# A decoder layer with 32 experts: expert choice ahead of the softmax weights, and weights loaded in 32 KB runs

**Trace summary.** How to read it: one execution, slowest core, us unless ns; L and a number is a source line. 1 busy time by engine, 2 the same in 40 slices (tenths; PEclk the granted TensorE clock), 3 DMA queues, 4 the chain that set the end, 5 groups by cost and what they waited for, 6 DMA issues and landing times.

```text
span 1176.0 us, 13768 instructions
## 1 busy us (share of the span) xinstructions
PE 1131.6 (96%) x5821; PEld 554.2 (47%) x5821; DVE 344.1 (29%) x626; ACT 127.1 (11%) x227; POOL 20.6 (2%) x28
## 2 busy tenths in 40 slices
PE   5999999999999999999999999999999999999996
PEld 3868887454444444444444444444444444443442
DVE  4297963632212211212121222111211121121113
ACT  2113231130001000000000011000000100000001
POOL 0000500000000000000000000000000000000000
PEclk9999999989999999999999999999999999999999
DMA  9999686579899999999999999999999999999995
GB/s 344 387 351 343 242 327 245 213 311 412 344 422 429 427 427 427 429 429 429 429 429 430 428 429 428 429 429 428 428 428 429 428 429 429 429 428 428 427 420 212
DMA packets 59035, 461.87 MB, mean 393 GB/s; under 512 B 5870, under 2 KB 7918, under 8 KB 34042
## 3 DMA queue, kind: packets, MB, share of 16 engines
q1 hardware_dynamic: 55504, 458.24, 93.9%
q10 hardware_dynamic: 3498, 3.15, 0.9%
HBM read 460.33 MB, written 1.05 MB: 392 GB/s over the span
## 4 chain that ended last, share of the span: by engine, by line
PE 73%; DMA 24%; DVE 2%; ACT 0%; issue 0%; DVEq 0%; ACTq 0%
PE bank L1452 39%; DMA ring<-w_up 24%; PE bank L1438 8%; PE bank L1284 6%; PE bank L1478 4%; PE bank L1223 4%; PE bank L1383 2%; PE bank L1567 2%; PE bank L1369 2%; PE bank L1278 2%; PE bank L1472 1%; PE bank L1204 1%; PE bank L1459 1%; PE bank L1444 1%; DMA small<-c 0%; PE bank L1309 0%
## 5 line engine op out<-in xcount | busy, mean ns | idle before, releaser
L1452 PE MATMUL bank<-ring,feat_region 128*64 128x512 f32 x2944 | 650.1, 596 | 19.3 <-DMA ring<-w_up 19.3
L1452 PEld LDWEIGHTS bank<-ring,feat_region 128*64 128x64 f32 x2944 | 204.9, 137 | 439.5 <-issue 400.2
L1438 PEld LDWEIGHTS bank<-row_region,ln_tok 128*128 128x128 f32 x1024 | 118.3, 194 | 20.3 <-issue 19.4
L1438 PE MATMUL bank<-row_region,ln_tok 128*128 128x64 f32 x1024 | 122.8, 279 | 0.7 <-DVE row_region L979 0.7
L1036 DVE TENSOR_TENSOR gate_region<-bank,row_region 128x512 f32<-128x512 f32 x31 | 21.4, 691 | 249.4 <-PE bank L1452 249.4
L1014 DVE TENSOR_SCALAR gate_region<-bank 128x512 f32<-128x512 f32 x31 | 21.4, 691 | 205.2 <-PE bank L1459 205.2
L1026 DVE TENSOR_SCALAR acc_region<-bank 128x512 f32<-128x512 f32 x31 | 21.4, 691 | 178.1 <-PE bank L1459 178.1
L1284 PE MATMUL bank<-feat_region,ring 128*128 128x256 f32 x320 | 70.6, 380 | 0.0
L1478 PE MATMUL bank<-gate_region 64*128 64x512 f32 x264 | 65.9, 616 | 0.8 <-DVE gate_region L1059 0.8
L1284 PEld LDWEIGHTS bank<-feat_region,ring 128*128 128x128 f32 x320 | 60.3, 190 | 10.1 <-issue 2.2
L693 ACT ACTIVATE gate_region<-bank 128x256 f32<-128x256 f32 x31 | 11.9, 383 | 471.3 <-PE bank L1444 471.3
(11 more groups left out here) (240 smaller groups left out, 582.5 us busy)
## 6 DMA issues: line engine op xcount, KB each, us to landing
ring<-w_gate SPq DMA_DIRECT2D x62, 2048.0 KB, 28.3
ring<-w_down SPq DMA_DIRECT2D x62, 2048.0 KB, 33.6
ring<-w_up SPq DMA_DIRECT2D x60, 2048.0 KB, 32.2
ring<-w_ada SPq DMA_DIRECT2D x8, 2048.0 KB, 15.2
ring<-w_in SPq DMA_DIRECT2D x6, 2048.0 KB, 13.5
ring<-w_ada SPq DMA_DIRECT2D x16, 512.0 KB, 11.7
ring<-w_in SPq DMA_DIRECT2D x7, 1024.0 KB, 14.0
ring<-w_o SPq DMA_DIRECT2D x2, 2048.0 KB, 8.7
```

Source lines behind the costliest of these rows:

```text
L1438: last = nc.tensor.matmul(M_BANK[:, k * CAP:(k + 1) * CAP], u2[:, t, k * P:(k + 1) * P], pick_tok[:, b, t, :], start=t == 0, stop=t == NT - 1)
L1452: last = nc.tensor.matmul(dst[hf * CAP:(hf + 1) * CAP, :], lhs(k0 + k), tiles[k][:, hf * HALF:(hf + 1) * HALF], start=first and k == 0, st ...
```

**Old kernel.**

| | before |
|---|---|
| timed, median of three | 1178.19 us |
| profiled execution, time | 1177.92 us |
| profiled execution, span | 1176.0 us |
| TensorE busy | 1131.6 us (96%) |
| VectorE, ScalarE busy | 344.1 us (29%), 127.1 us (11%) |
| moved by DMA | 461.87 MB, of which 402.65 MB are expert weights (32 x 3 x 1024 x 1024 x 4 B) |
| chain that ended last | PE 73%, DMA 24% |
| gather of an expert's tokens (L1438, 32 products) on that chain | 5.44 us at 243.51 us, 3.71 us at 265.91 us |
| two units on TensorE (L1452, 32 products) on that chain | 8.14 us at 249.95 us, 7.02 us at 258.68 us |

**Task.**

```
logits = xt @ w_router + b_router                 # 256 x 32
top_val, top_idx = top_k(logits, 4)
probs = softmax(top_val)
# for each expert e, on the tokens that chose it:
g  = minimum(xb @ w_gate[e] + b_gate[e], 7)       # w_gate, w_up, w_down: 1024 x 1024 each
up = clip(xb @ w_up[e] + b_up[e], -7, 7)
h  = g * sigmoid(1.702 * g) * (up + 1)
y  = h @ w_down[e] + b_down[e]
# out = sum of probs * y over a token's experts; then
x  = layer_norm(alpha * x + (1 + gate2) * out, ln2_g, ln2_b)
```

**Modification.** The loop of six turns loads a whole matrix of 4 MB by one transfer, with 32 KB in one run per partition, into two neighbouring slots; it waits until both units there have been used. All turns now deal the rows of a matrix to partitions as eight neighbouring rows each; the first and the last turn still load by units. The columns of gate and up that make a half are now four of each eight, so TensorE streams these weights with a stride. Router weights, modulation rows and the normalised tokens are laid out to match.

The choice of experts is summed from the comparisons of the top indices, ahead of the softmax weights, and the counting of ranks waits for that alone. ScalarE makes its two copies of transposed tokens ahead of both exponentials. The idle products are placed anew.

```diff
+        def matrix_view(q):
+            s = RING[2 * (q % (SLOTS // 2))]
+            return ring[:, s * SLOT:(s + 2) * SLOT].rearrange("p (k n) -> p k n", k=KT)
+        def matrix_source(expert, which):
+            return expert_rows[which][bass.ds(expert * D, D), :].rearrange("(p k) n -> p k n", k=KT)
         def expert_source(expert, k):
-            rows = expert_rows[k // 2][bass.ds(expert * D + HALF * (k % 2), HALF), :]
-            return rows.rearrange("(p k) n -> p k n", k=4)
+            return matrix_source(expert, k // 2)[:, 4 * (k % 2):4 * (k % 2) + 4, :]
+        def half_cols(tile, hf):
+            return tile.rearrange("p (a k) -> p a k", k=KT)[:, :, 4 * hf:4 * hf + 4]
...
             with sp.Fori(1, TURNS - 1) as i:
-                for n in range(BODY * UNITS):
-                    load_unit(i, n)
+                for q in range(BODY * MATRICES):
+                    sp.wait_ge(pe_unit_used, i * (BODY * UNITS) + (2 * q + 1 - SLOTS + 1))
+                    sp.dma_start(matrix_view(q - 1), matrix_source(i * BODY + q // MATRICES, q % MATRICES)) \
+                      .then_inc(slot_landed[RING[2 * ((q - 1) % (SLOTS // 2))]], 16)
...
-            u2_t_half(1, 0)
-            top_exp(0)
-            u2_t_half(1, 1)
-            top_exp(1)
+            for b in range(2):
+                u2_t_half(1, b)
+            for t in range(NT):
+                top_exp(t)
...
                 step(nc.vector.max(top_v[:, t, :], logits), moe_chain)
-                step(nc.vector.tensor_scalar(top_n[:, t:t + 1], top_v[:, t, 0:1], -1.0, None, ALU.mult), top_ready)
                 step(nc.vector.max_index(top_i[:, t, :], top_v[:, t, :], logits), moe_chain)
...
+                step(nc.vector.tensor_reduce(chosen_f[:, t, :], terms[:, t].rearrange("p k e -> p e k"), AX.X, ALU.add),
+                     moe_chain)
+                step(nc.vector.tensor_copy(chosen[:, t, :], chosen_f[:, t, :]), chosen_ready)
+                step(nc.vector.tensor_scalar(top_n[:, t:t + 1], top_v[:, t, 0:1], -1.0, None, ALU.mult), top_ready)
+            dve.wait_ge(rank_done, 1)
+            step(nc.vector.scalar_tensor_tensor(out=rank1[:, :, 0:NE],
...
+            pick_expert(0, 0).then_inc(picked, 1)
             dve.wait_ge(top_exp_ready, NT)
...
             step(nc.vector.tensor_reduce(weight[:, :, 0:NE], terms.rearrange("p t k e -> p t e k"), AX.X, ALU.add),
-                 moe_chain)
-            step(nc.vector.tensor_scalar(chosen, weight[:, :, 0:NE], 0.0, None, ALU.is_gt), weight_ready)
-            step(nc.vector.tensor_scalar(chosen_f, weight[:, :, 0:NE], 0.0, None, ALU.is_gt), moe_chain)
...
-                keep_busy(2)
-                for n in ((0, 1, 2), (3,))[t]:
-                    if n == 0:
-                        pe.wait_ge(scaled_ready, 1)
-                    if n == 2:
-                        keep_busy(1)
-                        pe.wait_ge(moments_ready, 2 + 2 * NT)
-                        pe.wait_ge(gate2_ready, 1)
+                pe.wait_ge(scaled_ready, 1)
+                if t == 1:
+                    pe.wait_ge(gate2_ready, 1)
+                for n in (2 * t, 2 * t + 1):
                     nc.tensor.matmul(bank[n][:, :], scaled_ident, x_tok[:, n // 2, (n % 2) * HALF:(n % 2 + 1) * HALF],
                                      start=True, stop=False).then_inc(seeded, 1)
-
-            pe.wait_ge(weight_ready, 1)
+                if t == 0:
+                    keep_busy(4)
             pe.wait_ge(tri_ready, 1)
+            pe.wait_ge(chosen_ready, NT)
...
-                        last = nc.tensor.matmul(dst[hf * CAP:(hf + 1) * CAP, :], lhs(k0 + k),
-                                                tiles[k][:, hf * HALF:(hf + 1) * HALF],
+                        last = nc.tensor.matmul(dst[hf * CAP:(hf + 1) * CAP, :], lhs(k0 + k), cols(tiles[k], hf),
...
+            keep_busy(1, 4, S)
             pe.wait_ge(picked, 1)
             gather(0).then_inc(gather_done, 1)
+            pe.wait_ge(weight_ready, 1)
...
+                        if not first and k % 2 == 1:
+                            if experts < BODY:
+                                pe.wait_ge(slot_landed[s], 16 * (BODY * UNITS // SLOTS + FILLS[s] + m // SLOTS + 1))
+                            return
```

More of the change, by code:

```diff
@@ L51 @@
 TURNS = NE // BODY
+MATRICES = UNITS // 2
 PIECES = (2, 2, 2, 4, 2, 4)
@@ L209, in layer_kernel @@
         tri_bf = view(attn_region, 584, 64, BF16)
-        chosen_f = terms[:, :, 0, :]
+        chosen_f = weight[:, :, 0:NE]
         y = view(gate_region, 3072, HALF)
@@ L290, in layer_kernel @@
                        [late_rows[:, 0, :], late_rows[:, 1, :], late_rows[:, 2, :], spare_tile]]
+        def matrix_view(q):
[3 more added lines that the diff above has]
+            return expert_rows[which][bass.ds(expert * D, D), :].rearrange("(p k) n -> p k n", k=KT)
         def expert_source(expert, k):
-            rows = expert_rows[k // 2][bass.ds(expert * D + HALF * (k % 2), HALF), :]
-            return rows.rearrange("(p k) n -> p k n", k=4)
-        def feature_cols(k):
-            return slice(HALF * (k // 4) + k % 4, HALF * (k // 4 + 1), 4)
+            return matrix_source(expert, k // 2)[:, 4 * (k % 2):4 * (k % 2) + 4, :]
+        def half_cols(tile, hf):
+            return tile.rearrange("p (a k) -> p a k", k=KT)[:, :, 4 * hf:4 * hf + 4]
         ld_x, ld_c, ld_const, ld_masks = [sem("ld_x0"), sem("ld_x1")], sem("ld_c"), sem("ld_const"), sem("ld_masks")
@@ L354, in layer_kernel @@
         weight_ready = sem("weight_ready")
+        chosen_ready = sem("chosen_ready")
         weight_t_done = sem("weight_t_done")
@@ L596, in _ @@
                           allow_slow_non_contiguous=True).then_inc(ld_pool, 16)
-            act.dma_start(router_w[:, 0:KT, :].rearrange("p (c q) e -> p c q e", c=2),
-                          w_router[0].rearrange("(c p q) e -> p c q e", c=2, q=4)) \
+            act.dma_start(router_w[:, 0:KT, :], w_router[0].rearrange("(p k) e -> p k e", k=KT)) \
                .then_inc(ld_router, 16)
@@ L798, in plain_norm @@
                 for hf in range(2):
-                    cols = slice(hf * HALF, (hf + 1) * HALF)
-                    step(nc.vector.tensor_scalar(u2[:, t, cols].rearrange("p (q a) -> p q a", q=4),
-                                                 x_tok[:, t, cols].rearrange("p (a q) -> p q a", q=4),
+                    tiles = slice(4 * hf, 4 * hf + 4)
+                    step(nc.vector.tensor_scalar(u2[:, t, :].rearrange("p (k a) -> p k a", k=KT)[:, tiles, :],
+                                                 x_tok[:, t, :].rearrange("p (a k) -> p k a", k=KT)[:, tiles, :],
                                                  moments[:, t, 0:1], rstd[:, t:t + 1], ALU.subtract, ALU.mult),
@@ L961, in _ @@
                                              ALU.is_equal), moe_chain)
-            dve.wait_ge(top_exp_ready, NT)
-            step(nc.vector.reciprocal(top_r, top_s), moe_chain)
-            step(nc.vector.tensor_tensor(top_e, top_e, top_r.unsqueeze(2).to_broadcast([P, NT, TOP_K]), ALU.mult),
-                 moe_chain)
[L966 to L969, removed]
-            step(nc.vector.tensor_scalar(chosen, weight[:, :, 0:NE], 0.0, None, ALU.is_gt), weight_ready)
-            step(nc.vector.tensor_scalar(chosen_f, weight[:, :, 0:NE], 0.0, None, ALU.is_gt), moe_chain)
+                step(nc.vector.tensor_reduce(chosen_f[:, t, :], terms[:, t].rearrange("p k e -> p e k"), AX.X, ALU.add),
+                     moe_chain)
+                step(nc.vector.tensor_copy(chosen[:, t, :], chosen_f[:, t, :]), chosen_ready)
+                step(nc.vector.tensor_scalar(top_n[:, t:t + 1], top_v[:, t, 0:1], -1.0, None, ALU.mult), top_ready)
             dve.wait_ge(rank_done, 1)
@@ L997, in _ @@
             pick_expert(0, 0).then_inc(picked, 1)
+            dve.wait_ge(top_exp_ready, NT)
+            step(nc.vector.reciprocal(top_r, top_s), moe_chain)
+            step(nc.vector.tensor_tensor(top_e, top_e, top_r.unsqueeze(2).to_broadcast([P, NT, TOP_K]), ALU.mult),
+                 moe_chain)
+            step(nc.vector.tensor_tensor(terms, terms, top_e.unsqueeze(3).to_broadcast([P, NT, TOP_K, NE]), ALU.mult),
+                 moe_chain)
+            step(nc.vector.tensor_reduce(weight[:, :, 0:NE], terms.rearrange("p t k e -> p t e k"), AX.X, ALU.add),
+                 weight_ready)
             pick_biases(0, 0)
@@ L1265, in row_groups @@
                 for g in range(4):
-                    nc.tensor.matmul(bank[5][32 * g:32 * g + 32, :], one.to_broadcast([P, 32]), late_acc[:, g, :],
+                    tiles = late_acc[:, 2 * (g // 2):2 * (g // 2) + 2, :].rearrange("p b (a k) -> p k (b a)", k=KT)
+                    nc.tensor.matmul(bank[5][32 * g:32 * g + 32, :], one.to_broadcast([P, 32]),
+                                     tiles[:, 4 * (g % 2):4 * (g % 2) + 4, :],
                                      start=True, stop=True).then_inc(acc_read, 1)
@@ L1343, in _ @@
```

(30 more changed lines are left out.)

**Forecast.** The prediction took DMA transfers to set the end from about 310 us on. Its terms summed as 1178.2 - 5.7 - 1.3 - 1.5 + 2.4 = 1172.1 us; it forecast 1172 us, 8 times in 10 between 1166 and 1177.

**Outcome.** The kernel now needs 0.74% less time.

The changed kernel takes 1169.62 us (median of four runs, 1169.54 to 1169.98) against 1178.18 us before: a ratio of 0.9926 with a 95% interval of 0.9912 to 0.9940, or 8.6 us less. The profiled execution took 1169.6 us, with a span of 1167.8 us.

The account below looks back on a forecast made before the run.

Parts of the forecast that it names:

- That transfers set the end, so that an earlier start and a higher rate both count in full: From about 310 us to the last load: DMA share 1.01, an expert's bytes take 29.4 us against 27.85 us of TensorE.
- That 10 ns go with each run, whatever its length, and 32 KB runs move 432 GB/s: Loads of the six turns: 428 GB/s becomes about 432, so 705 us become 699, a gain of 5.7 us.
- That leaving the softmax steps out brings the first gather forward by 1.3 us: Start of the experts: choice without softmax steps brings the gather, and all loads behind, forward by about 1.3 us.
- That the clock may hold, counted at half, 1.5 us: First gather and two units: clock at 0.50 costs 1.7 and 1.1 us; a shorter pause may save half, 1.5 us.
- That the wait for a second used slot empties the queues once and costs 2.4 us: First load of the loop: issue moves from 331.94 to 335.3 us, engines idle some 2.4 us, once.
- That a stride on gate and up might slow the products: Rival, gate and up products: 15% slower makes TensorE set the pace at 29.95 us, about 1190 us; chance of slower 0.09.

**Why the prediction was right, and which of its steps were mis-sized.**

The forecast was 1172 us with a range of 1166 to 1177; 1169.62 us was measured. The main cause of the gain is twofold, in nearly equal parts: a start that is 4.3 us earlier, most of it because TensorE's clock no longer falls to half during the first expert's gather and first products, and weights that come faster in longer runs, 4.3 us net. With the old loads put back into the changed kernel, 4.3 of the 8.6 us remained (1174.13 us beside 1178.44 us).

**That transfers set the end, so that an earlier start and a higher rate both count in full:** this held. Two experts take 58.73 us before and 58.30 us after wherever TensorE waits for weights, and the 4.2 us by which the second pair of weight units started earlier came out as 4.3 us at the end in the changed kernel with the old loads. An idle stretch of the queues did not count in full, as the wait for a second slot below shows.

**That 10 ns go with each run, whatever its length, and 32 KB runs move 432 GB/s:** this held, at 432 GB/s for 428. A DMA engine's time for a run is 312 ns at 8 KB, 613 ns at 16 KB and 1216 ns at 32 KB. The Trainium skill (DMA: Bandwidth & Descriptors, "Where 436 GB/s comes from") puts the ceiling on the SBUF side at 435.2 GB/s; the trace agrees as far as it goes, as 432 lies under it. By the pace the gain over the 24 experts of the loop is 24 x 0.215 = 5.2 us, where 5.7 us were forecast. That it is the run's length and not the size of a transfer was shown by 4 MB transfers in runs of 16 KB put into the old kernel: 429 GB/s, and 1179.22 us beside 1178.44 us.

**That leaving the softmax steps out brings the first gather forward by 1.3 us:** this held. The gather starts 1.07 us earlier in the trace, and 1.20 us earlier counted from the second logits.

**That the clock may hold, counted at half, 1.5 us:** this term was mis-sized. The clock held in all four traces with the early choice: it is 1.00 at 247 to 250 us, where it was 0.50 after a pause in which TensorE worked 0.73 us between 242 and 244 us. In the old kernel it fell at 245.4 us, in the middle of the gather, and rose at 252.2 us. The gather took 3.79 us instead of 5.44, the eight small products behind it 0.63 instead of 1.07, and the first two units 7.09 instead of 8.21, 3.2 us together. Two idle products in that pause, with the old choice and the old loads, brought 3.9 us alone (1174.63 us beside 1178.55 us). And the one run in 19 of the unchanged kernel with a granted clock of 0.997 over the span, where the others have 0.993 to 0.995, took 1173.99 us beside 1178.44 us. So most of what the early choice gave, it gave by shortening a pause. The idle products placed anew were not needed for the clock: with them in their old places it stayed at full and the kernel took 1170.27 us, while the first gather started 0.4 us later.

**That the wait for a second used slot empties the queues once and costs 2.4 us:** the hole came where it was foreseen, at 330 to 340 us, with a DMA share of 0.82 for 0.99, or 1.7 us. Its price was too high. With the hole alone (the old kernel with 4 MB transfers in two runs of 16 KB) the kernel took 0.8 us more, with an interval from -0.6 to 2.2 us; with the hole filled in the changed kernel, whose first matrix of the loop then came in two halves, the time was 1170.26 us, no gain. What the step left out is that a transfer is in only when its slowest part is. Over the hole the last of a transfer's sixteen parts went from 1.82 us behind the first to 0.46 us behind, so it lost less time than the mean. Filling the hole brought the last part forward by 0.8 us through the loop, not by 1.7; then the last part fell 1.5 us further behind at 1099 us, and the transfer that TensorE waited for last landed at 1113.75 us instead of 1112.96. What set it back, and whether that happens in every execution, stays open.

**That a stride on gate and up might slow the products:** the rival did not come about, with 594 ns for 596. The Trainium skill (SBUF — State Buffer, "Door 1: The DMA port swizzle") says that consecutive accesses to the same 16-byte line, which holds four float32, run at full rate; the trace agrees, as groups of just four float32 cost nothing here.

The sum by what was measured: 4.3 us from the start and 4.3 us from the loads make the 8.6 us; the forecast had 2.8 and 3.3. For the loads, 5.2 us of rate less the 0.8 us of the hole would be 4.4 us; the interval of each comparison is wider than that difference.

**What to carry to other kernels.**

Where transfers set the end, read the time of one run per engine at the lengths that the trace has; two lengths give the fixed cost, and so the rate of a third. A short pause of TensorE ahead of a long stretch can cost more than its own length: here 1.6 us ahead of the gather, in which TensorE made only three small products, were followed by 3.2 us lost at half clock, and two idle products without any use took that loss away. A hole in the mean DMA share can cost less than it looks, as the slowest part of the transfers need not have been held up by all of it: here 0.8 us of 1.7.

**What was not expected of the hardware.**

The parts of one transfer drift apart by microseconds and stay so: in the kernel before, first and last part lay 2.66 us apart for hundreds of microseconds and 4.11 us at the last weights. A hole in the DMA share at 330 to 340 us drew them together, from 1.82 to 0.46 us in the changed kernel, and they drifted apart again to 2.06 us. Filling that hole, with the loop's first matrix loaded in two halves, left them further apart (2.96 us, 4.55 us at the end), and the kernel ended no earlier (1170.26 us for 1169.62).
